# Query and hidden products taken before the third norm's root, with the scaling moved to VectorE

## What was changed

- The last residual sum is no longer normalised before use. VectorE makes a high part `x*g` and a low part of it as each channel group is ready, and the query tiles and the hidden tiles read these. The filler matmuls of this norm go, and the first two query tiles are no longer interleaved.
- TensorE also sums squares per token on partitions (two columns wide), and ScalarE makes roots of these; the key scores are scaled by them in four ScalarE operations in place of one copy.
- The hidden products go to four banks. VectorE multiplies each tile by the root into SBUF, and gelu reads it from there. VectorE scales tile e-4 just ahead of the low part of tile e.
- ScalarE casts the weights of tile e+3 ahead of the gelu of tile e.
- Key biases start after the fifth value tile, the two output tiles that are begun during attention get other parts, and one filler of the last memory head is moved behind its columns. Two buffers are at other addresses.

```diff
     for i in range(1, 8):
         tile("v2", i, 2, T)
-    STEPS.append(("key_biases",))
+        if i == 4:
+            STEPS.append(("key_biases",))
...
         if j == 12:
-            out_part(0, 0, 3)
+            out_part(0, 0, 2)
         elif j == 13:
-            out_part(1, 0, 3)
+            out_part(1, 0, 2)
+            out_part(0, 2, 4)
         elif j == 14:
-            out_part(0, 3, 6)
+            out_part(1, 2, 4)
+            out_part(0, 4, 5)
...
+        STEPS.append(("early_high", "h2", f))
+        STEPS.append(("early_low", "h2", f))
         STEPS.append(("square", "h2", f))
         if 0 < f < KD - 1:
             STEPS.append(("sum", "h2", f))
+    part(len(PROJ), 0, 4)
     STEPS.append(("norm", "h2"))
-    STEPS.append(("high_h", "h2"))
-    side_by_side("wq")
-    part(len(PROJ), 0, 4)
+    STEPS.append(("first_channels",))
+    tile("wq", 0, KD, P)
+    part(len(PROJ), 0, 2)
...
+                    if key in ("h2", ):
+                        for tb in range(TB):
+                            to, tokens = ax[(i + 1) % 2][:, 2 * tb:2 * tb + 2], slice(tb * P, (tb + 1) * P)
+                            mm(to, rs[:, tokens], ones[:, 0:2], start=True, stop=False)
+                            last = mm(to, sq[:, j % NQ, tokens], ones[:, 0:2], start=False, stop=True)
+                        last.then_inc(s_tok, 1)
...
-                    keep_busy(i, 3)
+                    if key not in EARLY_PHASES:
+                        keep_busy(i, 3)
...
             def hidden(e, slot):
 
                 pe.wait_ge(s_ulo, e + 1)
-                at_least(pe, s_gelu, e - 1)
+                at_least(pe, s_hs, e - 3)
...
-                        last = mm(bank[slot % 2][:, :], U4[:, slot, w, k, :], x[:, k, :],
...
+                        last = mm(bank[slot][:, :], U4[:, slot, w, k, :], x("h2", k),
...
             def kept_tile(e, slot):
-                act.wait_ge(s_hid, e + 1)
-                at_least(act, s_kept[slot], (e - slot) * 8)
-                A(AF[:, slot, :], bank[slot % 2][:, :], ACT.Gelu).then_inc(s_gelu, 1)
                 high_u(e + 3, (slot + 3) % 4)
+                act.wait_ge(s_hs, e + 1)
+                A(AF[:, slot, :], AF[:, slot, :], ACT.Gelu).then_inc(s_gelu, 1)
...
+            def early_parts(key, k, low):
...
+                    V.tensor_scalar(early_high(key, k), x, g, None, ALU.mult).then_inc(s_early_high, 1)
+                    return
+                dve.wait_ge(s_early_high, early_no(key, k))
+                V.scalar_tensor_tensor(early_low(key, k), x, g, early_high(key, k).bitcast(F32),
+                                       ALU.mult, ALU.subtract).then_inc(s_early_low, 1)
...
+            def scale_hidden(e, slot):
+
+                dve.wait_ge(s_hid, e + 1)
+                at_least(dve, s_kept[slot], (e - slot) * 8)
+                V.tensor_tensor(AF[:, slot, :], bank[slot][:, :], roots("h2"), ALU.mult).then_inc(s_hs, 1)
...
+            def next_low_u(e):
+
+                if e >= 4:
+                    scale_hidden(e - 4, e % 4)
+                low_u(e, e % 4)
```

More of the change, by code:

```diff
@@ L291, in build_schedule @@
         filler()
-        filler()
+        if h + 1 < MEM_HEADS:
+            filler()
         STEPS.append(("W", a, TB - 1))
@@ L295, in build_schedule @@
             columns(a, kb)
+        if h + 1 == MEM_HEADS:
+            filler()
         if h + 1 < MEM_HEADS:
@@ L398, in build_schedule @@
         if j == ATT2 - 1:
[L399 to L403, removed]
+            out_part(0, 5, 7)
+            out_part(1, 4, 7)
+        if j > 10:
+            STEPS.append(("split", "o", *{11: (0, 2), 12: (2, 4), 13: (4, 5), 14: (5, 7), 15: (7, KD)}[j]))
     for f in range(KD):
@@ L412, in build_schedule @@
             STEPS.append(("sum", "h2", f))
+    part(len(PROJ), 0, 4)
     STEPS.append(("norm", "h2"))
-    STEPS.append(("high_h", "h2"))
-    side_by_side("wq")
-    part(len(PROJ), 0, 4)
+    STEPS.append(("first_channels",))
+    tile("wq", 0, KD, P)
+    part(len(PROJ), 0, 2)
     STEPS.append(("keys", 0))
[L418 to L423, removed]
+    for i in range(1, 2 * PEER_HEADS):
+        tile("wq", i, KD, P)
+        if i > 1:
+            STEPS.append(("keys", i - 1))
     STEPS.append(("keys", 2 * PEER_HEADS - 1))
@@ L537, in program @@
         o = HH + 12288
+        root_rows = region(spare_off, T)
         oT = region(o, 12 * T, 12)
@@ L559, in rt @@
             return region(TAIL + off, n, k, (tail, TAIL))
-        UR = rt(0, 4 * 1024, 4)
+        UR = region(HH, 4 * 1024, 4)
         AF = rt(12288, 4 * T, 4)
@@ L591, in program @@
         U2_third = place("u_split_third", TAIL + 10240, [2, KD, P], F32R)
-        V2 = [place("v_split0", TAIL + 4096, [2, 2, D], F32R), place("v_split1", HH, [2, 2, D], F32R)]
+        V2 = [place("v_split0", TAIL + 4096, [2, 2, D], F32R), place("v_split1", HH + 4096, [2, 2, D], F32R)]
         A2 = place("a_split", TAIL + 16384, [4, 2, TD], F32R)
@@ L690, in program @@
         s_twice = [[sem(f"second_query_copies{u}"), sem(f"second_key_copies{u}")] for u in range(2)]
+        s_early_high = sem("early_high_parts")
+        s_early_low = sem("early_low_parts")
+        s_scaled = sem("projections_scaled")
+        s_tok = sem("token_sums_done")
+        s_tokrs = sem("token_roots_done")
+        s_hs = sem("hidden_scaled")
         s_fmag = sem("forget_magnitudes_ready")
@@ L835, in program, with early_high, early_low, early_no @@
         H_NO = {"x": 0, "x2": 1, "h2": 2}
+        EARLY_PHASES = ("h2", )
+        def early_high(key, k):
+            return oh[0][:, k, :]
+        def early_low(key, k):
+            return hl[:, k, :] if key == "h2" else (KA if key == "x" else QA)[:, k, :] if k < 4 else \
+                (oh[1] if key == "x" else KA)[:, k - 4, :]
+        def early_no(key, k):
+            return KD * EARLY_PHASES.index(key) + k + 1
+        scaled_no = {}
+        for s in STEPS:
+            if s[0] == "scaled":
+                scaled_no[s[1]] = len(scaled_no) + 1
+        def wait_evacuated(eng, n):
+            if n in scaled_no:
+                eng.wait_ge(s_scaled, scaled_no[n])
+            else:
+                eng.wait_ge(s_evac, ev(n))
+        def roots(key):
+            return root_rows if key in ("h2",) else rs
         parts0 = {key: sum(n for _, n in PHASES[:i]) for i, (key, _) in enumerate(PHASES)}
@@ L1198, in proj @@
                 if n >= 2 and k_begin == 0:
-                    pe.wait_ge(s_evac, ev(n - 2))
+                    wait_evacuated(pe, n - 2)
                     if PROJ[n - 2][0] == "qk2":
@@ L1220, in split @@
                     u = unit[n]
-                    phase = {"lat": "x", "br": "b", "wo": "y", "wf": "x2", "wo2": "o", "wq": "h2"}.get(kind)
+                    phase = {"lat": "x", "br": "b", "wo": "y", "wf": "x2", "wo2": "o"}.get(kind)
                     first = i < 3 if kind == "br" else i == 0
+                    early = {"wq": "h2"}.get(kind)
                     x_low = {"br": ol, "wo": yl, "wo2": ol}.get(kind, hl)
@@ L1228, in split @@
                         high = oh[t // 8][:, t % 8, :] if kind == "br" else hh[:, t, :]
-                        for j, (part, x) in enumerate(((0, high), (0, x_low[:, t, :]), (1, high))):
+                        low = x_low[:, t, :]
+                        if early:
+                            high, low = early_high(early, t), early_low(early, t)
+                            if kind == "wq" and i == 0:
+                                pe.wait_ge(s_early_low, early_no("h2", t))
+                        for j, (part, x) in enumerate(((0, high), (0, low), (1, high))):
                             last = mm(ps[0:m, :], flat(u, part)[:, k * m:(k + 1) * m], x,
@@ L1470, in hidden @@
                 pe.wait_ge(s_ulo, e + 1)
-                at_least(pe, s_gelu, e - 1)
+                at_least(pe, s_hs, e - 3)
+                if isinstance(e, int) and e == 2:
+                    pe.wait_ge(s_hxc, 8)
                 for k in range(KD):
-                    for w, x in ((0, hh), (0, hl), (1, hh)):
-                        last = mm(bank[slot % 2][:, :], U4[:, slot, w, k, :], x[:, k, :],
-                                  start=(k == 0 and x is hh and w == 0), stop=(k == KD - 1 and w == 1))
+                    for j, (w, x) in enumerate(((0, early_high), (0, early_low), (1, early_high))):
+                        last = mm(bank[slot][:, :], U4[:, slot, w, k, :], x("h2", k),
+                                  start=(k == 0 and j == 0), stop=(k == KD - 1 and j == 2))
                 last.then_inc(s_hid, 1)
@@ L1502, in _ @@
             rounds(pe, NT // 4, lambda it, _: [hidden(it * 4 + u, u) for u in range(4)], first=True)
+            pe.wait_ge(s_hs, NT)
             for q in range(4):
@@ L1691, in norm @@
                     act.wait_ge(s_norm, j - 1)
-                r = rs[0:rows, 0:N]
+                r = roots(key)[0:rows, 0:N]
                 if key == "x":
@@ L1698, in norm @@
```

(104 more changed lines are left out.)

## The computation

```python
h = h + mixed @ w_out[layer]
xn2 = rms_norm(h, norm2_g[layer])          # h * rsqrt(mean(h*h) + eps) * g
# peer_ffn, for chunks xc of xn2:
q = (xc @ wq).reshape(PEER_CHUNK, PEER_HEADS, 2, PEER_HALF)
s = jnp.einsum('chpd,hpkd->chpk', q, subkeys)
s1, i1 = lax.top_k(s[:, :, 0], PEER_TOPK)  # 16 of 128, twice; then 16 of 256 pairs
...
g = jax.nn.softmax(cs, axis=-1)
hid = jnp.einsum('cd,chkd->chk', xc, ug)   # ug, vg: rows of 16384 experts
a = jax.nn.gelu(hid, approximate=False) * g
out = jnp.einsum('chk,chkd->cd', a, vg)
```

## Baseline

| What | Value |
|---|---|
| Median of three runs | 2272.39 us |
| Profiled execution, its own time | 2269.04 us |
| Its span | 2267.2 us |
| PE busy | 2210.5 us (97%) |
| DVE busy | 1304.5 us (58%) |
| ACT busy | 902.4 us (40%) |
| POOL busy | 1244.4 us (55%) |
| Granted TensorE clock, mean of the span | 0.995 |
| Hidden tiles (first expert loop) | from 1035.16 us, 691.14 us of PE |

### Its profile

How to read it: one execution, slowest core, us unless ns; L and a number is a source line. 1 busy time by engine, 2 the same in 40 slices (tenths; PEclk the granted TensorE clock), 3 DMA queues, 4 the chain that set the end, 5 groups by cost and what they waited for, 6 DMA issues and landing times.

```text
span 2267.2 us, 29807 instructions
## 1 busy us (share of the span) xinstructions
PE 2210.5 (97%) x9694; PEld 1736.1 (77%) x9694; DVE 1304.5 (58%) x2401; ACT 902.4 (40%) x1429; POOL 1244.4 (55%) x824
## 2 busy tenths in 40 slices
PE   8999999999999998999999999999999999999998
PEld 5666665777777776788888888888887888888886
DVE  5454332225643685797676665222223988888887
ACT  4565544335544554434323333222222433333333
POOL 3432022244434332268888888888886655555553
PEclk9999999999999999999999999999999999999999
DMA  7664233325423221245666666666656999999996
GB/s 244 200 212 150 79 89 125 90 92 171 149 75 103 76 85 47 93 94 90 147 144 148 140 147 145 144 148 127 113 105 190 351 325 358 349 356 350 353 356 241
DMA packets 240050, 396.96 MB, mean 175 GB/s; under 512 B 87992, under 2 KB 162744, under 8 KB 239712
## 3 DMA queue, kind: packets, MB, share of 16 engines
q1 hardware_dynamic: 161088, 328.48, 44.6%
q0 software_dynamic: 78880, 67.50, 14.9%
HBM read 330.60 MB, written 61.01 MB: 173 GB/s over the span
## 4 chain that ended last, share of the span: by engine, by line
PE 58%; DVE 2%; ACT 0%; DMA 0%; issue 0%; SPq 0%; DVEq 0%; ACTq 0%
PE bank L1474 30%; PE bank L1485 23%; PE bank L1230 4%; PE bank L1457 0%; ACT staged L1525 0%; DMA tail<-gates 0%; DVE u_split L2278 0%; DVE low L1966 0%; DVE tail L2210 0%; DVE tail L2245 0%; DVE tail L2243 0%; DVE tail L2246 0%; DVE tail L2189 0%; DVE staged L2192 0%; DVE tail L2199 0%
## 5 line engine op out<-in xcount | busy, mean ns | idle before, releaser
L1107 POOL DMA_INDIRECT gates<-low x384 | 627.9, 1635 | 140.3 <-issue 116.8
L1474 PE MATMUL bank<-h_high,u_tiles_split 128*128 128x512 f32 x2048 | 630.9, 389 | 2.2 <-DVE u_tiles_split L2177 2.2
L1075 POOL TENSOR_TENSOR u_split<-blocks,u_split 128x1024 fp32r<-128x1024 f32 (+1 forms) x102 | 245.2, 2404 | 586.7 <-ACT u_split L1629 558.0
L1230 PE MATMUL bank<-h_high,u_split 128*128 128x512 f32 x1664 | 540.5, 400 | 10.8 <-POOL u_split L1075 6.8
L1485 PE MATMUL bank<-v_split,a_split 128*128 128x512 f32 x2286 | 520.2, 390 | 2.8 <-DVE a_split L2317 2.8
L1485 PEld LDWEIGHTS bank<-v_split,a_split 128*128 128x128 f32 x2286 | 430.1, 188 | 92.9 <-DVE v_split L2314 3.1
L1474 PEld LDWEIGHTS bank<-h_high,u_tiles_split 128*128 128x128 f32 x2048 | 384.6, 188 | 81.9 <-issue 2.4
L1474 PE MATMUL bank<-h_low,u_tiles_split 128*128 128x512 f32 x1024 | 398.6, 389 | 0.0
L1230 PEld LDWEIGHTS bank<-h_high,u_split 128*128 128x128 f32 x1664 | 313.7, 189 | 86.6 <-issue 21.3
L2177 DVE TENSOR_TENSOR u_tiles_split<-tail,u_tiles_split 128x1024 fp32r<-128x1024 f32 x128 | 157.1, 1228 | 361.5 <-ACT u_tiles_split L1816 360.6
L1230 PE MATMUL bank<-h_low,u_split 128*128 128x512 f32 (+1 forms) x704 | 274.4, 390 | 0.0
(11 more groups left out here) (232 smaller groups left out, 2360.9 us busy)
## 6 DMA issues: line engine op xcount, KB each, us to landing
tail<-in_uT SPq DMA_DIRECT2D x128, 512.0 KB, 3.8
tail<-in_v SPq DMA_DIRECT2D x128, 512.0 KB, 5.4
gates<-blocks SPq DMA_DIRECT2D x32, 768.0 KB, 5.8
tail<-gates SPq DMA_DIRECT2D x128, 192.0 KB, 5.6
kept_hidden<-tail SPq DMA_DIRECT2D x96, 192.0 KB, 1.9
tail<-kept_hidden SPq DMA_DIRECT2D x96, 192.0 KB, 5.7
blocks<-in_r SPq DMA_DIRECT2D x24, 512.0 KB, 4.0
blocks<-in_conv SPq DMA_DIRECT2D x16, 512.0 KB, 4.4
```

What stands on the lines that cost most here:

```text
L1075: nc.gpsimd.tensor_tensor(flat(u, 1)[:, 0:n], ring[:, loads[0] % NW, 0:n], flat(u, 0)[:, 0:n].bitcast(F32), ALU.subtract).then_inc(s_wlo, 1)
L1107: nc.gpsimd.indirect_dma_start(gate_elements, bass.IndirectOffsetOnAxis(ap=expert_no[tb][:, k:k + 1], axis=0), expert_gate[tb][:, k:k + 1] ...
L1230: last = mm(ps[0:m, :], flat(u, part)[:, k * m:(k + 1) * m], x, start=(k == 0 and j == 0), stop=(k == nk - 1 and j == 2))
L1474: last = mm(bank[slot % 2][:, :], U4[:, slot, w, k, :], x[:, k, :], start=(k == 0 and x is hh and w == 0), stop=(k == KD - 1 and w == 1))
```

## Measured

The kernel now needs 23.1% more time.

| | Before | After |
|---|---|---|
| Median | 2271.95 us (4 runs) | 2796.89 us (4 runs) |
| Ratio | 1 | 1.2312 (95% interval 1.2296 to 1.2327) |
| Span of the profiled execution | 2267.2 us | 2793.0 us |
| First hidden matmul starts | 1035.2 us | 1029.4 us |
| First matmul of the second expert loop | 1734.5 us | 2260.0 us |

The kernel became 23% slower. The part ahead of the hidden stage gained 5.8 us, the hidden stage lost 531.3 us, and the two together, +525.5 us, are all but 0.3 us of the difference of the spans (525.8 us).

What follows compares the result with a forecast made beforehand. TensorE was taken to set the time almost everywhere. About +38 us from its starving in the expert stage, less 9 us gained ahead of it, gave about +29 us: 2301 us, range 2276 to 2316.

Steps and rivals of the forecast that it cites:

- VectorE scales tile n-4, ScalarE can only then do that tile's gelu and after it the cast of tile n: Expert stage: VectorE waits for this cast before its low part, 1.64 us from gelu's start, 2.26 us more per tile.
- Afterwards VectorE needs about 3.6 us a tile and costs nothing: Expert tiles after retrieval ends: VectorE's need of about 3.6 us a tile was claimed to add no time.
- The ring's price during retrieval, 30 to 45 us: Expert stage while VectorE retrieves: scaling, gelu, cast and low part in turn starve TensorE by 30 to 45 us.
- not 0.6: Retrieval: VectorE's forecast deficit of about 0.6 us a tile over some 68 tiles, 40 us.
- The 5 to 10 us for table loads in the ring: Expert stage during retrieval: the exponentials' table loads on ScalarE may add 5 to 10 us.
- not 0.62: Expert stage: VectorE's scaling of one activation tile, forecast at about 0.62 us, half of its 1.23 us operation.
- The gain ahead of the hidden stage, 8 to 10 us: Before the expert stage: less TensorE idle time at the norm and in other gaps, 8 to 10 us less in all.
- the norm (3 to 4 us forecast): Third norm: query tiles start before the root is there and the filler goes, saving 3 to 4 us.
- the other 4 to 7 us: Before the expert stage, outside the norm: key biases and output parts moved into gaps, an estimated 4 to 7 us saved.
- The other side, "the casts turn out to be ahead of VectorE because the lead of the weight tiles covers the ring": Expert stage: no tile starves, only the gaps before it count, 2262 us; chance of faster by over 0.2%: 0.17.

## Review

### Why the prediction was wrong

The forecast was 2301 us, with a range from 2276 to 2316; the kernel took 2796.89 us. The direction was right, the size was not, and one step is at fault for nearly all of it.

**The main cause.** In the hidden stage each weight tile is loaded by SyncE, and the load stands in its program behind the stores of an activation tile, which wait for that tile's gelu. Before, ScalarE did gelu first and cast afterwards, so a load issued behind one gelu had a whole tile's time to land before a cast needed it, and ScalarE waited 2.3 us for loads in the whole kernel. The change puts the cast of the tile three ahead in front of the gelu, and VectorE's scaling in front of the gelu too. Scaling, gelu, stores, load, cast and low part then form one closed ring of 8.48 us a tile, against 5.44 us of TensorE's work, and of about 11.3 us while VectorE also retrieves. ScalarE's wait for loads went from 2.3 to 585.8 us, and the hidden stage from 699.3 to 1230.6 us. With the cast moved ahead of gelu alone in the old kernel it took 2391.27 us (+120). In the changed kernel without the scaling it took 2381.74 us: the order of cast and gelu closes the ring, and the scaling inside it, with the retrieval's steps that stand around it, brings the other 415 us. In the changed kernel with each load issued one tile earlier and ahead of the stores, and the cast four tiles ahead, it took 2265.68 us, with all else of the change in place.

The scaling in that place and the cast ahead of the gelu come together. VectorE scales tile n-4 and makes the low part of tile n before it scales tile n-3. If ScalarE took the gelu of tile n-3 ahead of the cast of tile n, as before, the gelu would wait for the scaling, the scaling for the low part, and the low part for the cast behind that gelu: no engine could go on. This is read from the two programs; no run has that order.

**The step that failed: "VectorE scales tile n-4, ScalarE can only then do that tile's gelu and after it the cast of tile n".** The ring was seen, but it was drawn over two engines, and the weight tile was taken to be in place. It left out what the cast itself reads: the load of tile n, issued only after the gelu of tile n-4 and two stores. From the gelu's start to the low part's start it is not 1.64 us but 1919.57 - 1912.96 = 6.61 us, as the trace after shows. The missing piece was in the text of SyncE's program and in ScalarE's order.

**"Afterwards VectorE needs about 3.6 us a tile and costs nothing": wrong.** The ring is a latency, not a load on an engine, so it does not care that VectorE is mostly idle. After the retrieval a tile still took about 8.5 us, with VectorE busy about 22 us in each 100. The step holds once the load is out of the ring: with loads five tiles ahead the tiles after the retrieval came every 5.44 us.

**The ring's price during retrieval, 30 to 45 us: right in mechanism and near in size, once it is alone.** With loads one tile earlier and ahead of the stores the kernel took 2309.24 us; with the cast one tile further ahead as well, 2265.68 us. The difference of 43.6 us is what the ring of scaling, gelu, cast and low part costs. VectorE waited 209.2 us for casts in 122 tiles there, and TensorE 33.2 us for low parts; the other 10 us stand beside a granted clock of 0.96 from 1050 to 1400 us, against 1.00 in the faster of the two, and the prediction had no term for that. What VectorE lacked in each tile was also more than forecast: VectorE took 74.3 us for 12 tiles (1113.33 to 1187.60), 6.19 a tile, which is 0.75 us over TensorE's 5.44 and not 0.6. So some luck is in the total. The 5 to 10 us for table loads in the ring are neither confirmed nor refuted: the loads measured 1.28 us each, with 10 of them from 1050 to 1400 us, and no run takes them out. The scaling measured 0.69 us, not 0.62. With the ring open it cost nothing that the time shows.

**The gain ahead of the hidden stage, 8 to 10 us: too high.** It was 5.8 us: the first hidden matmul started at 1029.4 instead of 1035.2 us. From the end of the last output tile on, which holds the norm (3 to 4 us forecast), the gain was 3.7 us; ahead of it, where most of the other 4 to 7 us were expected, it was 2.1 us (the tile's last matmul started at 916.59 instead of 918.69 us). The wait for GpSimd's weight splits, which the prediction named as part of the gap there, hardly shrank: 6.8 us before, 3.6 and 2.9 us after. TensorE's token sums at the norm, which the sum had no term for, took about 1.7 us (921.69 to 923.40).

**The other side, "the casts turn out to be ahead of VectorE because the lead of the weight tiles covers the ring", 2262 us: not so here.** Four tiles were in flight in the changed kernel, and its tiles still came at the ring's pace, since the turn closes within one tile. With both rings opened the kernel took 2265.68 us, near that time.

What the trace alone had suggested and the runs corrected: with the load ahead of the stores of its own tile only, the kernel still took 2350.16 us, and moving the cast a tile further ahead on top of it made 2418.12 us. In both the load still hangs on the gelu of the tile before. Without VectorE's scaling the kernel still took 2381.74 us, so the scaling lengthens the ring through the load but is not what closes it.

### What to carry to other kernels

When an instruction is moved ahead in one engine's order, write down every engine and queue from its input back to itself, the transfers with their issue order too, and add up the turn; if it closes within one tile and is longer than the bottleneck's time for a tile, the kernel runs at the turn's pace, whatever the engines' busy shares. A prefetch issued behind a store takes over the store's waits: issue loads ahead of the waits that do not concern them. If the loss of a change is in a ring, moving one link may lengthen the next one; here only two moves together opened it wholly: the load alone, issued a tile earlier and ahead of the stores, left 2309.24 us, and load and cast together 2265.68 us.

### What the runs showed of the hardware

TensorE's granted clock fell in the starved stage without being the cause of the lost time. Windows of the kernel after: start and end, length, busy time of PE, PEld, DVE, ACT and POOL, then granted clock, DMA share and GB/s.
```profile
1200.00:1300.00 100.00, 63.61 (x214) 48.53 (x213) 39.08 (x120) 17.71 (x21) 61.52 (x38) 0.81 0.38 71
1900.00:2000.00 100.00, 76.58 (x285) 58.56 (x285) 21.92 (x24) 20.16 (x24) 0.00 (x0) 0.91 0.29 91
2300.00:2400.00 100.00, 100.00 (x443) 82.84 (x442) 85.99 (x110) 36.65 (x50) 61.11 (x51) 1.00 0.95 337
```
With TensorE idle for a few us in each tile the mean clock was 0.81, so part of the stretch ran at the lower level of 1.2 GHz, and the mean matmul of this stage took 444 ns instead of 389. It was back at 1.00, the level of 2.4 GHz, when the matmuls were dense again. The ring's turn holds no matmul, and VectorE's scaling waited for TensorE only once in the whole stage, 5.5 us, so the lower clock did not set the stage's pace. No run holds the clock fixed.

Casts, low parts and loads kept their durations from the kernel before to the one after (1041 and 1047 ns, 1228 and 1228 ns, 3.8 and 3.7 us to land), while the same stage took from 699 to 1231 us. With loads and casts earlier and the same arithmetic it took 701 us: the order alone made the difference.
